# Head sums in two fp32r passes inside a gate unit, the norm vector on another DMA queue, and a later spread of the first root factors

## What was changed

The norm vector `pv` is loaded by ScalarE's queue, not SyncE's. The first spread of root factors stands after six of the eight rows of the key tile, not after four. The squares of the heads are split into a high part (ScalarE) and the rest (VectorE), both fp32r, and each of the three sums over partitions is two fp32r products with fp32r ones; they stand between the two halves of gate unit G2, not ahead of it.

```diff
@@ tensors @@
+        ones_r = tensor("ones_r", [P, P], F32R)
...
+        sq_hi = at(XH, "sq_hi", [P, NH, N], F32R)
+        sq_lo = at(XH + 1088, "sq_lo", [P, NH, N], F32R)
@@ SyncE @@
-            sp.dma_start(pv[:], pvec).then_inc(pv_ld, 16)
             for u in range(4):
                 load(u)
@@ ScalarE @@
+            act.dma_start(pv[:], pvec).then_inc(pv_ld, 16)
             act.dma_start(lr_raw[:], lowrank).then_inc(lr_ld, 16)
...
             act.wait_ge(set_done, 1)
+            own(nc.scalar.activation(ones_r[:], ones[:, 0:P], ACT.Copy))
...
             nc.scalar.activation(osq[:], o[:], ACT.Square).then_inc(osq_act, 1)
+            act.wait_ge(osq_act, 1)
+            nc.scalar.activation(sq_hi[:], osq[:], ACT.Copy).then_inc(sqh_act, 1)
             gate(0)
@@ VectorE @@
             take("G1", ga[:, 2:4])
+            dve.wait_ge(sqh_act, 1)
+            nc.vector.tensor_tensor(sq_lo[:], osq[:], sq_hi[:].bitcast(F32), ALU.subtract).then_inc(sql_done, 1)
             take("G2", ga[:, 4:6])
@@ TensorE @@
                     if s == 0 and i == 1:
-                        key_tile(i, 0, 0, ps[:, 0, 0:256], range(KD // 2))
+                        key_tile(i, 0, 0, ps[:, 0, 0:256], range(KD - 2))
                         spread_scales(0)
-                        key_tile(i, 0, 0, ps[:, 0, 0:256], range(KD // 2, KD))
+                        key_tile(i, 0, 0, ps[:, 0, 0:256], range(KD - 2, KD))
...
             own_unit("G1", U["G", 1], hl)
-            pe.wait_ge(osq_act, 1)
-            mm(ps[:, 4, :].rearrange("p (h t) -> p h t", t=BLK), ones_t, osq[:, 0:4, 0:BLK], start=True, stop=True)
-            mm(ps[:, 5, :].rearrange("p (h t) -> p h t", t=BLK), ones_t, osq[:, 4:8, 0:BLK], start=True, stop=True)
-            mm(ps[:, 0, 0:NH * ST].rearrange("p (h t) -> p h t", t=ST), ones_t, osq[:, :, BLK:],
-               start=True, stop=True).then_inc(pe_sums, 1)
-            own_unit("G2", U["G", 2], hl)
+
+            def head_sums():
+
+                pe.wait_ge(sql_done, 1)
+                for out, h, t in ((ps[:, 4, :].rearrange("p (h t) -> p h t", t=BLK), slice(0, 4), slice(0, BLK)),
+                                  (ps[:, 5, :].rearrange("p (h t) -> p h t", t=BLK), slice(4, 8), slice(0, BLK)),
+                                  (ps[:, 0, 0:NH * ST].rearrange("p (h t) -> p h t", t=ST), slice(0, 8), slice(BLK, N))):
+                    mm(out, ones_r[:], sq_hi[:, h, t], start=True, stop=False)
+                    last = mm(out, ones_r[:], sq_lo[:, h, t], start=False, stop=True)
+                last.then_inc(pe_sums, 1)
+
+            own_unit("G2", U["G", 2], hl, head_sums)
             own_unit("G3", U["G", 3], hl)
```

More of the change, by code:

```diff
@@ L322, in build @@
         pe_o, o_done, osq_act, pe_sums, rr_act = sem("pe_o"), sem("o_done"), sem("osq_act"), sem("pe_sums"), sem("rr_act")
+        sqh_act, sql_done = sem("sqh_act"), sem("sql_done")
         gs_act, og_done = sem("gs_act"), sem("og_done")
```

## What the kernel has to compute

```python
def head_rmsnorm(o, g):
    return o * lax.rsqrt(jnp.mean(o * o, axis=-1, keepdims=True) + EPS) * g.astype(jnp.float32)
...
    oa = head_rmsnorm(oa, onorm_a) * jax.nn.silu(ga.reshape(B, T, H_A, DV_A))
...
    ob = head_rmsnorm(ob, onorm_b) * jax.nn.silu(gb.reshape(B, T, H_B, DV_B))
    o = jnp.concatenate([oa.reshape(B, T, H_A * DV_A), ob.reshape(B, T, H_B * DV_B)], axis=-1)
    return o.astype(h.dtype) @ w_o, sa, sb
```

## Where the time went without the edit

| what | us |
|---|---|
| time, median of 3 runs (369.5 to 369.69) | 369.67 |
| the profiled execution's own time | 369.96 |
| its span (slowest core) | 368.1 |
| TensorE busy, 98% of the span | 360.9 |
| VectorE, ScalarE busy | 132.0, 120.3 |
| TensorE's waits for ones, the first split, the diagonals, the last squares | 1.1, 0.4, 0.3, 0.3 |
| Square of all heads on ScalarE | 212.59 to 213.70 |
| three fp32 head sums, by the weight loads | 214.61 to 216.55 |
| three Ln and one Exp for the roots on ScalarE | 216.81 to 219.42 |
| scaling of the heads on VectorE starts | 220.93 |
| second, third gated pair starts on VectorE (then 0.9 to the end) | 223.27, 224.10 |
| output projection starts on TensorE | 224.07 |

### One profiled run, no edit

The page is one execution under the profiler, slowest core; times in us unless marked ns, Lnnn a source line. Parts: engine busy times, 40 slices in busy tenths (PEclk is TensorE's granted clock), DMA queues, the critical chain, the costliest instruction groups (busy, mean ns, idle before and its releaser), DMA issues.

```text
span 368.1 us, 6880 instructions; the slowest of 8 cores (367.0 to 368.1 us)
## 1 busy us (share of the span) xinstructions
PE 360.9 (98%) x3022; PEld 342.2 (93%) x3022; DVE 132.0 (36%) x255; ACT 120.3 (33%) x223; POOL 42.9 (12%) x62
## 2 busy tenths in 40 slices
PE   8999999999999999999999999999999999999994
PEld 6899999999999888888888989999999999999993
DVE  0874898968847021134102115111112111201113
ACT  1966959888754131211200063121000000010000
POOL 0000050003048900000000030140000000000010
PEclk9999999999999999999999999999999999999999
DMA  7997490302788507333203899789998888888201
GB/s 176 324 335 236 112 287 5 114 2 68 252 254 252 164 2 221 108 109 109 59 12 126 244 318 334 270 260 320 319 317 297 272 293 251 283 252 290 96 2 61
DMA packets 12430, 71.78 MB, mean 195 GB/s; under 512 B 1520, under 2 KB 2160, under 8 KB 5488
## 3 DMA queue, kind: packets, MB, share of 16 engines
q1 hardware_dynamic: 11952, 70.34, 60.7%
q0 software_dynamic: 160, 0.79, 0.5%
q10 hardware_dynamic: 288, 0.20, 0.2%
HBM read 69.98 MB, written 1.34 MB: 194 GB/s over the span
## 4 chain that ended last, share of the span: by engine, by line
PE 90%; DMA 6%; DVE 1%; ACT 1%; issue 0%; SPq 0%; DVEq 0%
PE ps L1658 22%; PE ps L1301 11%; PE ps L1675 11%; PE ps L1270 11%; PE ps L1271 10%; PE ps L1272 10%; PE ps L1630 4%; DMA raw<-in_R 3%; DMA raw<-in_A 3%; PE ps L1510 2%; PE ps L1514 1%; PE ps L1319 1%; PE ps L1349 1%; PE ps L1596 1%; PE ps L1330 0%; PE ps L1606 0%
## 5 line engine op out<-in xcount | busy, mean ns | idle before, releaser
L1658 PE MATMUL ps<-hx,raw 128*128 128x136 f32 x704 | 81.9, 279 | 0.0
L1658 PEld LDWEIGHTS ps<-hx,raw 128*128 128x128 f32 x704 | 81.7, 190 | 0.0
L1270 PE MATMUL ps<-x_hi,res_hi 128*128 128x256 f32 x144 | 41.7, 290 | 0.4 <-DVE res_lo L862 0.4
L1301 PE MATMUL ps<-hl,raw 128*128 128x136 f32 x352 | 42.0, 280 | 0.0
L1301 PEld LDWEIGHTS ps<-hl,raw 128*128 128x128 f32 x352 | 41.2, 190 | 0.2 <-issue 0.2
L1675 PE MATMUL ps<-hid,raw 128*128 128x136 f32 x352 | 40.9, 279 | 0.0
L1675 PEld LDWEIGHTS ps<-hid,raw 128*128 128x128 f32 x352 | 40.8, 190 | 0.0
L1271 PE MATMUL ps<-x_lo,res_hi 128*128 128x256 f32 x144 | 40.7, 283 | 0.0
L1272 PE MATMUL ps<-x_hi,res_lo 128*128 128x256 f32 x144 | 40.7, 283 | 0.0
L1270 PE MATMUL ps<-kt_hi,t_hi 128*128 128x512 f32 x112 | 39.0, 348 | 0.0
L1271 PE MATMUL ps<-kt_lo,t_hi 128*128 128x512 f32 x112 | 37.9, 338 | 0.0
(11 more groups left out here) (255 smaller groups left out, 485.1 us busy)
## 6 DMA issues: line engine op xcount, KB each, us to landing
raw<-in_F SPq DMA_DIRECT2D x22, 1024.0 KB, 8.9
raw<-in_D SPq DMA_DIRECT2D x8, 1024.0 KB, 6.7
raw<-in_V SPq DMA_DIRECT2D x4, 1024.0 KB, 6.4
raw<-in_S SPq DMA_DIRECT2D x8, 512.0 KB, 4.9
raw<-in_G SPq DMA_DIRECT2D x4, 1024.0 KB, 8.0
raw<-in_O SPq DMA_DIRECT2D x4, 1024.0 KB, 15.3
raw<-in_T SPq DMA_DIRECT2D x8, 448.0 KB, 5.4
raw<-in_R SPq DMA_DIRECT2D x3, 1024.0 KB, 12.5
```

The source lines that it names most:

```text
L1270: mm(out, a_hi, b_hi, start=first, stop=False, skip_group_check=shared)
L1301: last = mm(tile_ps(name, t), w[:, k, P * t:P * (t + 1)], acts[:, k, :], start=k == 0, stop=k == KD - 1)
L1658: last = mm(ps[:, bank + 2 * e + t, 0:N], w[:, k, P * t:P * (t + 1)], hx[:, k], start=k == 0, stop=k == KD - 1)
```

## On the chip

New time over old: 1.017, so slower.

The changed kernel takes 376.32 us (median of four runs, 375.43 to 376.5) against 369.68 us for the kernel before: a ratio of 1.017, with a 95% interval of 1.0157 to 1.0183. It is 6.6 us slower. The profiled execution took 375.43 us, with a span of 373.6 us on its slowest core, core 4 (371.0 to 373.6 over the eight cores, where the kernel before had 367.0 to 368.1).

What follows compares the result with a forecast made beforehand. TensorE, busy for 98% of the span, was taken to bound the kernel; gains of 0.3, 0.35 and 0.25 us made 0.9 us together, 369.67 to 368.8 us, expected between 368.2 and 369.5.

Steps and rivals of the forecast that it cites:

- The start: Kernel start: with the norm vector on the other queue, A lands earlier and TensorE's first key product gains 0.3 us.
- The gain for A itself: First A transfer: without the vector's 0.37 us issue ahead, issued and landing about 0.4 us earlier, put at 0.3 us.
- The later spread: First spread of root factors: two more rows (six products) fill 0.7 us and remove TensorE's wait, 0.35 us less.
- The head sums: Three sums of head squares: about 1.1 us instead of 1.94; 0.6 us leave TensorE's stream, some 0.25 us stay.
- late split squares: Head squares 1 us later than reckoned: sums, roots, gated pairs slip, no start gain, 370.5 us; chance of slower 0.04.

## Looking back

### Why the prediction was wrong

The forecast was 0.9 us faster, from three terms. The kernel is 6.6 us slower, and one term makes nearly all of the miss.

**The start (forecast: 0.3 us less; it cost 5.5 to 6.1 us).** This is the main cause. The forecast reckoned what A gains when the norm vector no longer stands ahead of it on SyncE's queue, 0.4 us of issue, and took it as given that the vector itself, and the low-rank weights behind it, would land as early as before. That is the step that failed. In the kernel before, the vector and the low-rank weights were issued first, at 0.75 us, and the two megabytes of A 0.42 us behind them; after the change A is issued at 0.74 us and the vector at 0.75 us, the low-rank weights only at 1.18 us. The vector then came with the first A transfer (first used at 8.12 us in the mean of the cores, not 2.85) and the low-rank weights with the second (12.05 us, not 3.44). TensorE's first product on data needs both, so it stood idle for 4.2 us on the slowest core and then ran some 3 us at the half clock. With the vector's load put back alone the kernel took 370.24 us, 6.1 us less; with that one load moved in the kernel before it took 375.33 us, 5.5 us more than that kernel. That it is the order, and not the queue, was shown by holding A back to 2.36 us with both small loads still on ScalarE's queue: they were there at 2.53 and 4.19 us and the kernel took 370.79 us.

Of this loss the half clock is the smaller part: with eight more of the products on constants that TensorE does until its data come, which kept it busy and the clock at 1.00, the changed kernel took 373.85 us, 2.5 us less than without them and still 4.0 us more than the kernel before. This division is rough, since on three cores these products lasted longer than the wait for the data.

The Trainium skill, DMA: Bandwidth & Descriptors, section "Issuing engines are not separate DMA queues", says that loads from different engines end on the same 16 DMA engines, and that a second issuer saves only issue time, which is usually small. The trace agrees: the saving was 0.43 us of issue (A at 0.74, not 1.17 us). The Trainium skill, DMA: Bandwidth & Descriptors, section "Queues, rings and completion order", says that a transfer's completion signal lands only after every earlier write of its DMA engine, across queues. The low-rank weights' 0.16 to 0.20 us behind the second A on all eight cores agree with that. The Trainium skill says in the same section that a DMA engine takes turns between queues packet by packet; by that alone 18 KB should not have stayed behind a megabyte, as here it did. Whether the small loads' bytes or only their signals were late is not told apart by any run here.

**The gain for A itself** shows in the first of its two transfers only. In the three kernels that issue A ahead of the vector ScalarE splits the first transfer at 7.92 to 8.12 us in the mean of the cores, in the four that issue the vector 0.4 us ahead of A at 8.34 to 8.78; the second is split at 11.77 to 12.02 and at 11.70 to 12.12 us, no earlier. So this part of the term was about right, and nothing came of it, since TensorE waited for the low-rank weights behind the second transfer.

**The later spread (forecast: 0.35 us less; it cost 0.6 to 1.4 us).** A spread is the product that lays the root factors of a block's tokens over the partitions; it was moved behind six more products to fill a wait of 0.30 us for its diagonals. That wait did go. But the next rows hang on the first spread: from it to the second one it is 11.04 us through ScalarE and VectorE where the first stands late, and 11.04 to 11.15 us, without a wait, where it stands early. TensorE's own work between the two was as long as that chain before; with six products moved ahead of the first spread it is some 0.7 us shorter, and TensorE waits 0.62 us at the second. With the spread's edit alone the kernel took 370.67 us, a ratio of 1.0026 (1.0015 to 1.0038). The forecast looked at the wait that it removed and not at who waits for the product that it delayed. The 0.30 us were also a reading of the slowest core; the timelines show no such wait there on the other seven.

**The head sums (forecast: 0.25 us less of 0.6 us taken out).** This holds, mechanism and size: 0.26 to 0.28 us by the traces on each of the eight cores; by the time, a ratio of 0.9990 (0.9981 to 1.0000) with this edit alone, whose interval just reaches no change. The three sums of the heads' squares hold the weight loads for 1.16 us where the forecast had 1.1 and the kernel before 1.94; VectorE then waits for the roots and TensorE 0.30 us for the third gated pair, as forecast, and part of the gain is lost there.

The forecast saw the strongest way to end slower in late split squares; these came in time. The real one, small loads behind large ones, was not among its cases, though it had read from the trace that the vector was issued ahead of A.

### What to carry to other kernels

A small load that the first work needs belongs ahead of the large ones in time of issue, over all queues together; here another queue did not let it overtake, and 0.4 us saved at the issue of the large transfers was paid with more than 5 us. Before moving a transfer, ask when it lands from its new place, not only what its old place gains. And before moving a product later to remove its wait, look for the chain that begins with it: here the wait only went to that chain's end, and grew.

### What the hardware showed that was not expected

Two megabytes issued 1.18 us later (2.36 against 1.18 us) were split only 0.2 us (the first) and 0.75 us (the second) later, in the mean of the eight cores. And a load of 18 KB, issued 0.01 us behind a megabyte from another queue, was first used at 7.26 to 8.92 us on the eight cores, the moment in which ScalarE, which waits for it and for that megabyte, begins; issued 0.42 us ahead of that megabyte it was first used at 2.69 to 3.02 us.
